# Token-tile-wise starts of three norm-and-project stages and a tile-wise memory attention in an fp32-split transformer kernel

## The edit

In a start of form T, the first four chunks are done for token tile 0 as soon as that tile's high and low parts are there, each chunk waiting for its own low part; the transposes of tile 1 are put among these products, and then the four chunks of tile 1 follow. VectorE makes the low parts of tile 0 before it adds tile 1 to `h`, and adds the first 512 columns of tile 1 in two halves. In a start of form C, the product waits chunk by chunk, and the second quarter's transposes of tile 1 come inside the product. The transposes of the later quarters come a chunk or two sooner, and the splits of weight units move behind the parts of `h`. The fillers of a start go from 6, 3, 4 to 6, 2, 0 (`cq`, `q0`), from 1, 4, 4 to 1, 4, 3 (`xq`), and from 3, 3, 4 to 3, 2, 0 (`gate0`). In the memory attention the copy of the query is shared by ScalarE and VectorE (two heads each), the logits wait for the heads they use, and `xo0` is done tile by tile, each tile when its own values are split; the 5 fillers ahead of it are gone.

```diff
                     pe.wait_ge(split_done, pos.n("unit", g.unit + n + 1 + SLOTS))
                     for k in range(g.ku):
                         c = n * g.ku + k
+                        if chunk_ready is not None:
+                            chunk_ready(c)
                         first, final = c == 0, c == g.kchunks - 1
                         high, low = part_of(hi[s], g, k), part_of(lo[s], g, k)
                         if g.form == "T":
...
                     if t == 0:
                         last.then_inc(first_tile, 1)
 
+            def tile_product(pos, g, a_h, a_l, tile_ready):
+
+                pe.wait_ge(acc_read[g.parity], pos.n("acc", g.turn + 1))
+                for t in range(NT):
+                    tile_ready(t)
+                    for n in range(g.units):
+                        s = (g.unit + n) % SLOTS
+                        if t == 0:
+                            pe.wait_ge(split_done, pos.n("unit", g.unit + n + 1 + SLOTS))
+                        for k in range(KU):
+                            c = n * KU + k
+                            o = acc[g.parity][:, t, :]
+                            ah, al = a_h[:, c, t * P:(t + 1) * P], a_l[:, c, t * P:(t + 1) * P]
+                            nc.tensor.matmul(o, ah, hi[s][:, k, :], start=c == 0, stop=False)
+                            nc.tensor.matmul(o, ah, lo[s][:, k, :], start=False, stop=False)
+                            last = nc.tensor.matmul(o, al, hi[s][:, k, :], start=False, stop=c == g.kchunks - 1)
+                        if t == NT - 1:
+                            last.then_inc(unit_used, 1)
+
             def transposes(pos, turn, blocks, begins=True, ends=True):
 
                 o = take_turn(pe, pos, turn) if begins else tp[turn % 2]
...
                 for _ in range(n):
                     nc.tensor.matmul(acc[into][:, 0, :], src[:, 0, 0:P], src[:, 0:2, :], start=True, stop=True)
 
-            FILL_IN = {0: (6, 3, 4), 1: (1, 4, 4), 2: (3, 3, 4)}
-
-            def raw_norm(pos, k, tag, turns, g):
+            FILL_IN = {0: (6, 2, 0), 1: (1, 4, 3), 2: (3, 2, 0)}
+
+            def raw_start(pos, k, tag, turns, g):
 
                 src = cqh if k else h2h
                 before, between, behind = FILL_IN[k]
-
-                def tile(o, q, t):
-                    for c in range(4):
+                a = (accC if g.form == "C" else acc)[g.parity]
+                by_tile = g.form == "T"
+
+                def tile(o, q, t, chunks=range(4)):
+                    for c in chunks:
                         last = nc.tensor.transpose(o[:, c, t * P:(t + 1) * P],
                                                    h[:, t, (4 * q + c) * P:(4 * q + c + 1) * P], ident[:, :])
                     return last
 
-                def quad(q):
-                    o = take_turn(pe, pos, turns[f"{tag}{q}"])
-                    for t in range(NT):
-                        pe.wait_ge(h_quads, pos.n(24, 8 * k + 2 * q + t + 1))
-                        last = tile(o, q, t)
-                    last.then_inc(tp_full, 1)
-
-                both = [take_turn(pe, pos, turns[f"{tag}{q}"]) for q in (0, 1)]
+                def quad(q, t):
+                    o = take_turn(pe, pos, turns[f"{tag}{q}"]) if t == 0 else tp[turns[f"{tag}{q}"] % 2]
+                    pe.wait_ge(h_quads, pos.n(24, 8 * k + 2 * q + t + 1))
+                    last = tile(o, q, t)
+                    if t == NT - 1:
+                        last.then_inc(tp_full, 1)
+
+                def tile_chunk(c, t):
+                    s, k_ = (g.unit + c // KU) % SLOTS, c % KU
+                    pe.wait_ge(tile_low, pos.n(24, 8 * k - 8 + 4 * t + c + 1))
+                    part, o = slice(t * P, (t + 1) * P), a[:, t, :]
+                    ah, al = xh[:, c, part], xl[:, c, part]
+                    nc.tensor.matmul(o, ah, hi[s][:, k_, :], start=c == 0, stop=False)
+                    nc.tensor.matmul(o, ah, lo[s][:, k_, :], start=False, stop=False)
+                    return nc.tensor.matmul(o, al, hi[s][:, k_, :], start=False, stop=False)
+
+                def low_half_done(c):
+                    pe.wait_ge(tile_low, pos.n(24, 8 * k - 8 + 2 * c + 2))
+
+                def second_tile():
+                    pe.wait_ge(h_first, pos.n(3, k))
+                    tile(first, 0, 1, (0, 1)).then_inc(tp_early, 1)
+                    pe.wait_ge(h_quads, pos.n(24, 8 * k + 3))
+                    tile(first, 0, 1, (2, 3)).then_inc(tp_full, 1)
+
+                first, second = [take_turn(pe, pos, turns[f"{tag}{q}"]) for q in (0, 1)]
                 pe.wait_ge(acc_read[g.parity], pos.n("acc", g.turn + 1))
                 if k:
                     pe.wait_ge(out_squares, pos.n(15, 5 * (k - 1) + 3))
-                for t in range(NT):
-                    stay_warm(g.parity, src, (before, between)[t])
-                    for q in (0, 1):
-                        pe.wait_ge(h_quads, pos.n(24, 8 * k + 2 * t + q + 1))
-                        last = tile(both[q], q, t)
-                        if t == NT - 1:
-                            last.then_inc(tp_full, 1)
-
-                def unit_ready(n):
-                    q = n // 2
-                    if n == 0:
-                        stay_warm(g.parity, src, behind)
-                    if n % 2 == 0:
+                stay_warm(g.parity, src, before)
+                pe.wait_ge(h_quads, pos.n(24, 8 * k + 1))
+                tile(first, 0, 0).then_inc(tp_early, 1)
+                pe.wait_ge(h_quads, pos.n(24, 8 * k + 2))
+                tile(second, 1, 0)
+                stay_warm(g.parity, src, between)
+                if by_tile:
+                    for c in range(4):
+                        if c % KU == 0:
+                            pe.wait_ge(split_done, pos.n("unit", g.unit + c // KU + 1 + SLOTS))
+                        if c == 3:
+                            pe.wait_ge(tile_low, pos.n(24, 8 * k - 8 + 4))
+                            second_tile()
+                        tile_chunk(c, 0)
+                    pe.wait_ge(h_quads, pos.n(24, 8 * k + 4))
+                    tile(second, 1, 1).then_inc(tp_full, 1)
+                    for c in range(4):
+                        last = tile_chunk(c, 1)
+                        if c % KU == KU - 1:
+                            last.then_inc(unit_used, 1)
+                else:
+                    second_tile()
+                    stay_warm(g.parity, src, behind)
+
+                def chunk_ready(c):
+                    q = c // 4
+                    if q == 0:
+                        low_half_done(c)
+                        if c == 2:
+                            pe.wait_ge(h_quads, pos.n(24, 8 * k + 4))
+                            tile(second, 1, 1).then_inc(tp_full, 1)
+                        return
+                    if c % 4 == 0:
                         pe.wait_ge(x_half, pos.n(12, 4 * k + q + 1))
-                    else:
+                    elif c % 4 == 2:
                         after_turn(pe, pos, turns[f"{tag}{q}"])
-                        if q < 2:
-                            quad(q + 2)
-
-                return unit_ready
+                    early = k > 0 and q == 2
+                    if q < 3 and c % 4 == 2 - early:
+                        quad(q + 1, 0)
+                    elif q < 3 and c % 4 == 3 - early:
+                        quad(q + 1, 1)
+
+                return chunk_ready
 
             def given_rows(pos):
 
...
 
                 for n in range(4):
                     squared = None if n < 2 else (lambda: pe.wait_ge(out_squares, pos.n(15, 5 * k + n - 1)))
-                    if n == 3:
+                    if n == 0 and k == 1:
+                        tile_product(pos, LG["xo0"], a_h, a_l, lambda t: pe.wait_ge(x_split, pos.n(2, t + 1)))
+                    elif n == 3:
                         last_product(pos, LG[f"{tag}{n}"], a_h, a_l, also_read=squared)
                     else:
                         product(pos, LG[f"{tag}{n}"], a_h, a_l, quad_ready=None if n else quad_ready,
...
 
             for layer in range(L):
                 pos = Pos(layer)
-                ready = raw_norm(pos, 0, "pre", LTP, LG["cq"]) if layer else given_rows(pos)
+                ready = {"chunk_ready": raw_start(pos, 0, "pre", LTP, LG["cq"])} if layer else \
+                    {"unit_ready": given_rows(pos)}
                 for step, *at in MIX:
                     if step == "unit":
                         g, n = at
                         if g is LG["qi0"] and n == 0:
                             after_turn(pe, pos, LTP["bq"])
                             after_turn(pe, pos, LTP["bkv"])
-                        if g.kchunks == KD:
-                            product(pos, g, xh, xl, only=n, unit_ready=ready if g is LG["cq"] else None)
+                        if g is LG["cq"]:
+                            if layer == 0 or n >= 4 // KU:
```

(128 more changed lines are left out.)

## What the kernel has to compute

```python
for l in range(DEPTH):                                  # DEPTH = 2, D_MODEL = 2048, SEQ = 256
    xn = rms_norm(h, mix_pre_g[l])
    proj = einsum('bsd,dc->bsc', xn, w_in[l])
    ...                                                 # mixers
    h = h + rms_norm(einsum('bsc,cd->bsd', mix, w_out[l]), mix_post_g[l])
    xa = memory_attention(rms_norm(h, x_pre_g[l]), rms_norm(mem, mem_g[l]), x_wq[l], x_wkv[l], x_wo[l])
    h = h + rms_norm(xa, x_post_g[l])
    ff = swiglu(rms_norm(h, f_pre_g[l]), f_w_gu[l], f_w_down[l])
    h = h + rms_norm(ff, f_post_g[l])

def memory_attention(h, mem_n, wq, wkv, wo):            # 4 heads of 128, 256 memory rows
    q = einsum('bsd,dhe->bshe', h, wq)
    kv = einsum('bmd,dche->bmche', mem_n, wkv)
    k, v = kv[:, :, 0], kv[:, :, 1]
    p = softmax(einsum('bshe,bmhe->bhsm', q, k) * X_DIM ** -0.5)
    return einsum('bshe,hed->bsd', einsum('bhsm,bmhe->bshe', p, v), wo)
```

## The kernel as it stood

| what | value |
| --- | --- |
| time, median of 3 (lowest to highest) | 3053.6 us (3052.72 to 3054.03) |
| the profiled execution: time, span | 3053.73 us, 3052.0 us |
| granted TensorE clock, mean | 1.0 of full speed |
| TensorE matmul busy | 3035.8 us, 99% of the span |
| VectorE, ScalarE busy | 1980.3 us (65%), 1523.8 us (50%) |
| chain that ended last: TensorE, VectorE, ScalarE | 90%, 5%, 2% |

### Profiler output for the unedited kernel

The page is one execution under the profiler, slowest core; times in us unless marked ns, Lnnn a source line. Parts: engine busy times, 40 slices in busy tenths (PEclk is TensorE's granted clock), DMA queues, the critical chain, the costliest instruction groups (busy, mean ns, idle before and its releaser), DMA issues.

```text
span 3052.0 us, 44952 instructions
## 1 busy us (share of the span) xinstructions
PE 3035.8 (99%) x16358; PEld 2595.6 (85%) x16358; DVE 1980.3 (65%) x2308; ACT 1523.8 (50%) x1989; POOL 69.2 (2%) x122
## 2 busy tenths in 40 slices
PE   9999999999999999999999999999999999999999
PEld 9898888888888888899888888888888899788887
DVE  6667766555555555767756666665565668888664
ACT  6645546444444444645546455555554555444543
POOL 0000100000000000000100000000000010000000
PEclk9999999999999999999999999999999999999999
DMA  9764554655555555554554666666666555676555
GB/s 332 241 184 163 186 174 148 221 192 192 189 188 191 190 192 188 175 178 164 183 178 139 226 220 204 203 199 208 217 207 207 172 183 187 219 231 223 166 192 173
DMA packets 167933, 596.91 MB, mean 196 GB/s; under 512 B 18845, under 2 KB 26201, under 8 KB 164953
## 3 DMA queue, kind: packets, MB, share of 16 engines
q1 hardware_dynamic: 150432, 545.33, 54.7%
q10 hardware_dynamic: 14888, 36.86, 3.5%
q0 software_dynamic: 2464, 12.67, 1.3%
HBM read 577.99 MB, written 17.07 MB: 195 GB/s over the span
## 4 chain that ended last, share of the span: by engine, by line
PE 90%; DVE 5%; ACT 2%; DVEq 1%; issue 1%; DMA 1%; ACTq 0%; POOL 0%; POOLq 0%; SPq 0%
PE acc L710 24%; PE acc L712 24%; PE acc L711 23%; PE acc L718 5%; PE acc L720 4%; PE acc L721 4%; PE tp L774 1%; DVE lo L1867 1%; DMA raw<-in_stream 1%; PE tp L814 0%; PE tp L937 0%; PE tp L1168 0%; PE acc L763 0%; PE acc L762 0%; PE acc L761 0%
## 5 line engine op out<-in xcount | busy, mean ns | idle before, releaser
L1867 DVE TENSOR_TENSOR lo<-raw,hi 128x1024 fp32r<-128x1024 f32 x1032 | 1245.6, 1214 | 816.0 <-ACT hi L1226 806.0
L1226 ACT ACTIVATE hi<-raw 128x1024 fp32r<-128x1024 f32 x1032 | 1078.7, 1050 | 1184.7 <-PE acc L712 972.5
L710 PE MATMUL acc<-hi,xh 128*128 128x512 f32 (+2 forms) x2504 | 971.0, 388 | 1.6 <-DVE xl L1982 1.2
L712 PE MATMUL acc<-hi,xl 128*128 128x512 f32 (+2 forms) x2504 | 963.5, 385 | 0.0
L711 PE MATMUL acc<-lo,xh 128*128 128x512 f32 (+2 forms) x2504 | 963.0, 385 | 0.0
L710 PEld LDWEIGHTS acc<-hi,xh 128*128 128x128 f32 x2504 | 470.4, 188 | 97.1 <-DVE xl L1982 3.5
L712 PEld LDWEIGHTS acc<-hi,xl 128*128 128x128 f32 x2504 | 470.2, 188 | 93.3
L711 PEld LDWEIGHTS acc<-lo,xh 128*128 128x128 f32 x2504 | 470.7, 188 | 90.1
L718 PE MATMUL acc<-xh,hi 128*128 128x256 f32 x1144 | 329.0, 288 | 1.2 <-DVE lo L1867 0.7
L720 PE MATMUL acc<-xl,hi 128*128 128x256 f32 x1144 | 323.6, 283 | 0.0
L721 PE MATMUL acc<-xh,lo 128*128 128x256 f32 x1144 | 323.5, 283 | 0.0
(11 more groups left out here) (424 smaller groups left out, 2568.0 us busy)
## 6 DMA issues: line engine op xcount, KB each, us to landing
raw<-in_stream SPq DMA_DIRECT2D x1032, 512.0 KB, 4.1
turn_scratch<-made ACTq DMA_DIRECT2D x8, 1024.0 KB, 6.8
gpost<-in_post_g POOLq DMA_DIRECT2D x6, 1024.0 KB, 5.2
rotc<-turn_scratch ACTq DMA_DIRECT2D x8, 512.0 KB, 6.7
rots<-turn_scratch ACTq DMA_DIRECT2D x8, 512.0 KB, 8.8
u_stack<-u_scratch ACTq DMA_DIRECT2D x24, 128.0 KB, 4.6
h<-in_mem ACTq DMA_DIRECT2D x2, 1024.0 KB, 7.4
xT<-in_x_cols ACTq DMA_DIRECT2D x4, 512.0 KB, 6.1
```

The source lines that it names most:

```text
L710: nc.tensor.matmul(o, ah, high, start=first, stop=False)
L712: last = nc.tensor.matmul(o, al, high, start=False, stop=final)
L1226: nc.scalar.activation(hi[s][:, :, 0:w], raw[s][:, :, 0:w], ACT.Copy).then_inc(hi_done, 1)
L1867: nc.vector.tensor_tensor(lo[s][:, :, 0:w], raw[s][:, :, 0:w], hi[s][:, :, 0:w].bitcast(F32), ALU.subtract).then_inc(split_done, 1)
```

## A guess before measuring

TensorE bounds the kernel but only bridges at the changed places; 7.2 + 0.6 + 4.0 = 11.8 us, less 1.2 us for hand-offs, gives 10.6 us and 3043.0 us, range 3036 to 3050 us.

## On the chip

New time over old: 1.0042, so close to no change.

The change made the kernel slower: 3066.72 us (median of 6 runs, 3064.83 to 3069.40) against 3054.03 us for the kernel before, a ratio of 1.0042 with a 95% interval of 1.0033 to 1.0052. The profiled execution took 3068.13 us, its span 3066.0 us. The forecast was 3043.0 us, so it missed the range and the direction. Of all runs told of here one, of the kernel with only the weight splits put back, was slow (3745.9 us at a granted clock of 0.752) and is left out of that kernel's numbers.

A forecast was written before the change was run, and what follows sets the result against it.

The forecast's parts named there:

- What bounds the kernel there: At the changed places TensorE, which bounds the kernel, only bridges with fillers and transposes while VectorE and ScalarE prepare chunks.
- The starts of form T: Tile 0's four chunks fill nearly 3 us of the gap, less 1 us for later tile 1 transposes: 7.2 us.
- The starts of form C: Two starts gain a finer wait but take transposes into the product: 0.3 us each, 0.6 us.
- The memory attention: Half the query copy leaves the chain, 0.4 us; `xo0` begins when tile 0 is split, 1.8 us: 4.0 us in all.
- 1.2 us taken off for hand-offs between engines: Deduction from the 11.8 us sum for new hand-offs between three engines, leaving 10.6 us.
- The strongest way to the other side: Short holes without fillers lower TensorE's clock after six starts: 18 us lost, 3061 us; called unlikely, chance of slower 0.07.

## Afterwards

### Why the prediction was wrong

The change touches six starts of a product on the freshly summed residual `h`. There VectorE adds the branch to `h` in quarters (512 of the 2048 columns, four 128-wide chunks), TensorE transposes them, ScalarE writes the high part of each transposed chunk and VectorE the low part; VectorE also splits the weight units that the product needs, in the same queue.

The main cause: the change let TensorE begin the product sooner, and at the same time moved VectorE's additions and the transposes of the later quarters back (third quarter 13.9 instead of 7.5 us behind the old product's end, at `cq`), with weight splits behind them, so TensorE ran into waits inside the product: 17.1 us on additions, low parts and above all splits (13.1 us). With those additions and transposes put back one quarter earlier and all else as changed, the kernel took 3052.7 us against 3066.7 with the change and 3054.0 before.

The late order is not the cause by itself, and putting VectorE's order back does not always help. Six kernels, those with the sooner start with the changed memory attention too:

| start of the product | third and fourth quarter | weight splits | us |
| --- | --- | --- | --- |
| before | before | before | 3054.0 |
| before | late | before | 3055.3 |
| sooner | late | changed | 3066.7 |
| sooner | earlier again | changed | 3052.7 |
| sooner | late | before | 3061.1 |
| sooner | earlier again | before | 3060.5 |

With the old start the late order cost 1.4 us (3055.25 against 3053.84 for the kernel before measured beside it, an interval that holds no change). With the sooner start and the splits at their old places the kernel was 6.5 and 7.1 us slower than before, whichever way the quarters stood. So what costs is a queue of VectorE that does not follow the sooner start. Even the best order with the sooner start still cost 2.5 us at `cq` and 2.6 us at `q0`, and won 0.2 to 0.4 us at each of the other four starts. The old start with the changed splits was not measured.

- *What bounds the kernel there.* The prediction said that TensorE only bridges while VectorE and ScalarE prepare chunks. Right for the gap. It did not ask whether the same two engines keep up behind the gap.
- *The starts of form T (tokens on the output rows: `gate0` twice, `cq`, `q0`) win 1.8 us each, 7.2 us.* This step failed. The head start itself was near that size: ahead of `gate0` the fifth chunk begins 9.54 us behind the old product's end (511.42 less 501.88) against 12.06 us before (514.63 less 502.57), and less the eight transposes that were still owed (0.79 us) that is 1.7 us; at `cq` the same sum gives 1.4 us (10.88 against 13.11, less 0.79). Then it was lost and more: `cq` and `q0` became 6.4 us longer each, `gate0` with its branch 0.6 and 0.5 us. The sum ended at the first product, where it should have followed VectorE's queue to the last quarter.
- *The starts of form C (channels on the output rows: `xq` twice) win 0.3 us each.* Also wrong: `xq` became 1.6 us longer in both layers; with the later quarters early again it was 0.2 and 0.3 us shorter than before, as forecast.
- *The memory attention wins 2.0 us a layer, 4.0 us.* Near: 1.7 and 2.0 us. The sooner start of `xo0` gave some 1.7 us in each layer. The shared copy of the query gave 0.4 us in the second layer and nothing in the first, where tile 0's split begins 12.65 us into the stage, as before. This term hangs on VectorE's queue too: with only the weight splits put back it was 0.8 and 1.2 us.
- *1.2 us taken off for hand-offs between engines.* No run shows this term.
- *The strongest way to the other side: the granted clock falls after each of six starts, 3 us each.* In the profiled execution it fell behind two, for 3.41 us at 1.2 GHz each, and not in the holes that the fillers left but behind waits of 2.36 us in the product. Eight matmuls started in each 3.41 us, 0.427 us apart; at the 0.227 us of the higher level they take 1.8 us, so some 1.6 us were lost each time, 3.2 us of the loss. The page "TensorE: Matmul & The Clock Gate" of the Trainium skill (section Terms) puts the penalty of throttled time at that time multiplied by 1 less the share of clock pulses passed; with the granted 0.5 this is an estimate of 1.7 us for 3.41 us, and the 1.6 us of the trace is close to it. The range never held this case, because the waits behind the start were not in it.

Even with the late quarters put right, the forecast 3043 was not reached. What remained was VectorE's own work: at `cq` TensorE, sooner at the second quarter, waited 2.58 us there for its low parts, behind a gain multiplication (1.23 us), the third quarter's addition (1.41 us) and a weight split (1.22 us). Without the two gain multiplications behind each of `cq` and `q0` (the result then lacks that gain) the wait was 1.33 us, the clock did not fall, and the kernel took 3048.3 us, 4.4 us less. The two stages became 2.8 and 2.9 us shorter, each by 1.25 us of that wait and some 1.6 us of the clock. Pulling the weight splits forward as well as the quarters made it worse (3060.5 us, waits of 3.70 and 2.50 us), since one more split then stood ahead of those low parts. Whether some order of VectorE's whole work keeps the head start was not tried.

### What to carry to other kernels

A start moved forward is worth only what the feeding engines can follow: when a gap is filled, write down for each quarter of the next product when its producer finishes and when the consumer will ask, at the new pace. Work that a producer did inside the old gap at no cost (here a gain multiplication and weight splits) becomes a wait when the gap shrinks. Test an order of work together with the start and the other orders it is meant for: moving the later quarters back cost 1.4 us with the old start; with the sooner start, moving them forward again won 14.0 us with one place of the weight splits and no more than 0.6 us, within the noise, with the other.
